# Stick-breaking attention: weights from two sigmoids and a reversed running product instead of a log-exp chain

## What was changed

ACT now reads the scores out of PSUM itself and takes two sigmoids, of -z into `left` and of z into `beta`. DVE sets the masked part of `left` to one (`max` with the new mask `upto`) and of `beta` to zero (`keep`), runs the reversed scan over `left` as a product, and multiplies `beta` by the product shifted by one column. PE turns `beta` and frees the score banks on `s_beta`. Both tiles exist twice (u even, u odd), and ACT takes the sigmoids of turn u+1 before it copies the turned weights of turn u. The gates of pairs 4 to 7 are one sigmoid from PSUM into `sg`; those of pairs 0 to 3 stay as they were. Two table loads are added on ACT: the sigmoid table ahead of pair 4, and the exp/ln table again after the merge.

```
+            def gate_direct(it, c):
+                act.wait_ge(g_mm, 2 * it + c + 1)
+                act.activation(sg[:, bass.ds(2 * it + c, 1), :], ps[:, 5 + c:6 + c, :], ACT.Sigmoid).then_inc(g_exp, 1)
+            def break_sticks(j, it, u):
+                W = P * (TT - u)
+                for a in range(2):
+                    act.wait_ge(score, 8 * it + 2 * u + a + 1)
+                    if u >= 2:
+                        act.wait_ge(pt_mm, 8 * it + 2 * u + a - 3)
+                    act.activation(left[u % 2][:, a, 0:W], ps[:, a, 0:W], ACT.Sigmoid, scale=-1.0).then_inc(s_left, 1)
+                    act.activation(beta[u % 2][:, a, 0:W], ps[:, a, 0:W], ACT.Sigmoid).then_inc(s_beta, 1)
...
-                        for a in range(2):
-                            act.wait_ge(s_z, 8 * j + 2 * u + a + 1)
-                            act.activation(wa[:, a, 0:W], wb[:, a, 0:W], ACT.Abs).then_inc(s_abs, 1)
...
-                            act.activation(wc[:, a, 0:W], wb[:, a, 0:W], ACT.Exp).then_inc(s_prob, 1)
+                    elif u == 0:
+                        break_sticks(j, it, 0)
                     if u == 0:
...
+                                gate_direct(it, c)
+                    if not fox and u < TT - 1:
+                        break_sticks(j, it, u + 1)
...
+            act.preload_act_table(ACT.Sigmoid)
             with act.Fori(0, PAIRS - 1) as j:
                 attend(j, j + PAIRS, False, False)
...
+            act.preload_act_table_set(EXP_LN)
...
                     else:
+                        L, B = left[u % 2], beta[u % 2]
+                        marks, kept = [], []
                         for a in range(2):
-                            dve.wait_ge(score, 8 * it + 2 * u + a + 1)
-                            dve.tensor_copy(wb[:, a, 0:W], ps[:, a, 0:W]).then_inc(s_z, 1)
...
+                            dve.wait_ge(s_left, 8 * j + 2 * u + a + 1)
+                            marks.append(own.mark(dve.tensor_tensor(L[:, a, dg], L[:, a, dg], upto[:], ALU.max)))
+                            dve.wait_ge(s_beta, 8 * j + 2 * u + a + 1)
+                            kept.append(own.mark(dve.tensor_tensor(B[:, a, dg], B[:, a, dg], keep[:], ALU.mult)))
                         for a in range(2):
                             own.wait(marks[a])
+                            rev = L[:, a, 0:W][:, ::-1]
+                            marks[a] = own.mark(dve.tensor_tensor_scan(
+                                rev, rev, zero[:, :].to_broadcast([P, W]), 1.0, ALU.mult, ALU.add))
                         for a in range(2):
+                            own.wait(kept[a])
                             own.wait(marks[a])
-                            dve.tensor_tensor(wb[:, a, dg], wb[:, a, dg], smask[:], ALU.add).then_inc(s_um, 1)
+                            dve.tensor_tensor(B[:, a, 0:W - 1], B[:, a, 0:W - 1], L[:, a, 1:W],
+                                              ALU.mult).then_inc(s_prob, 1)
```

More of the change, by code:

```diff
@@ L115, in build @@
         wc = at("wc", r[2] + 8 * KB, [P, 2, S])
+        wide_, narrow_ = 2 * S * 4, 2 * 384 * 4
+        left = [at("left0", r[2], [P, 2, S]), at("left1", r[2] + wide_, [P, 2, 384])]
+        beta = [at("beta0", r[2] + wide_ + narrow_, [P, 2, S]), at("beta1", r[2] + 2 * wide_ + narrow_, [P, 2, 384])]
         negf = at("negf", r[2] + 12 * KB, [P, 2, S])
@@ L181, in build @@
         keep = sm("keep", [P, P])
-        smask = sm("smask", [P, P])
+        upto = sm("upto", [P, P])
         tri = sm("tri", [P, P], BF16)
@@ L271, in build @@
         f_prob = sem("f_prob")
[L272 to L275, removed]
+        s_left = sem("s_left")
+        s_beta = sem("s_beta")
         s_prob = sem("s_prob")
@@ L516, in _ @@
                                pattern=[[-1, P]], channel_multiplier=1).then_inc(consts, 1)
-            pool.affine_select(out=smask[:], in_=smask[:], compare_op=ALU.is_gt, fill=-BIG, base=0,
-                               pattern=[[-1, P]], channel_multiplier=1).then_inc(consts, 1)
+            pool.affine_select(out=upto[:], in_=upto[:], compare_op=ALU.is_ge, fill=0.0, base=0,
+                               pattern=[[1, P]], channel_multiplier=-1).then_inc(consts, 1)
             pool.affine_select(out=tri[:], in_=tri[:], compare_op=ALU.is_gt, fill=0.0, base=0,
@@ L674, in attend @@
                                            accum_out=rs[:, 0, 2 * u + a:2 * u + a + 1]).then_inc(f_exp, 1)
-                    else:
-                        for a in range(2):
-                            act.wait_ge(s_z, 8 * j + 2 * u + a + 1)
-                            act.activation(wa[:, a, 0:W], wb[:, a, 0:W], ACT.Abs).then_inc(s_abs, 1)
[L679 to L689, removed]
-                            act.activation(wc[:, a, 0:W], wb[:, a, 0:W], ACT.Exp).then_inc(s_prob, 1)
-                    if u == 0:
-                        gate_exp(it, 0)
-                        gate_exp(it, 1)
+                    elif u == 0:
+                        break_sticks(j, it, 0)
+                    if u == 0:
+                        for c in range(2):
+                            if fox:
+                                gate_exp(it, c)
+                            else:
+                                gate_direct(it, c)
+                    if not fox and u < TT - 1:
+                        break_sticks(j, it, u + 1)
                     if u == 2:
-                        logs = gate_ln(own, it)
+                        if fox:
+                            logs = gate_ln(own, it)
                         if not last:
                             copy_vt(it + 2)
-                    if u == 3:
+                    if u == 3 and fox:
                         own.wait(logs)
@@ L893, in _ @@
             dve.wait_ge(f_out, 16)
-            OWN = {True: 8 + 8 + 8, False: 32}
+            OWN = {True: 8 + 8 + 8, False: 24}
             def attend(j, it, fox, last):
@@ L949, in attend @@
                             own.wait(marks[a])
[L950 to L956, removed]
@@ L957, in attend @@
-                        for a in range(2):
-                            own.wait(marks[a])
-                            dve.tensor_tensor(wb[:, a, dg], wb[:, a, dg], smask[:], ALU.add).then_inc(s_um, 1)
+                            dve.tensor_tensor(B[:, a, 0:W - 1], B[:, a, 0:W - 1], L[:, a, 1:W],
+                                              ALU.mult).then_inc(s_prob, 1)
                     dve.wait_ge(pt_mm, 8 * it + 2 * u + 2)
@@ L996, in _ @@
             dve.wait_ge(upf_rd, KT)
-            dve.wait_ge(g_ok, LAST + 1)
+            dve.wait_ge(g_exp, 2 * (LAST + 1))
             for k in range(KT):
@@ L1246, in attend @@
             def attend(j, it, fox, last):
-                read = f_read if fox else s_z
+                read = f_read if fox else s_beta
                 def scores(u):
@@ L1259, in turn @@
                     i = TT - 1 - u
+                    prob = wc if fox else beta[u % 2]
                     for a in range(2):
@@ L1262, in turn @@
                         for s in range(i + 1):
-                            mm = pe.transpose(ps[:, 2 + a, s * P:(s + 1) * P], wc[:, a, s * P:(s + 1) * P], ident[:])
+                            mm = pe.transpose(ps[:, 2 + a, s * P:(s + 1) * P], prob[:, a, s * P:(s + 1) * P], ident[:])
                         mm.then_inc(pt_mm, 1)
```

5 lines of the change are left out of this document (2 added, 3 removed).

## The computation

```
z = einsum('bhqd,bhkd->bhqk', qb, kf) * scale
strict = s_pos[None, :] < t_pos[:, None]
log_one_minus_beta = where(strict, log_sigmoid(-z), 0.0)
suffix = cumsum(log_one_minus_beta, axis=3, reverse=True) - log_one_minus_beta
a = where(strict, exp(log_sigmoid(z) + suffix), 0.0)
out = a v
...
merged = sigmoid(g_fox) * up_fox + sigmoid(g_sb) * up_sb
```

## Where the time went without the edit

| | |
|---|---|
| median of 3 runs | 1057.54 us (1056.95 to 1057.78) |
| span of the profiled execution | 1055.4 us |
| PE, DVE, ACT, POOL busy | 86%, 37%, 23%, 18% |
| four FoX pairs | to 214.3 us of the span |
| stick-breaking pairs 4, 5, 6 | 214.3 to 345.4 us |
| pair 7 | 345.4 to 394.7 us |
| merge, output projection, norm, routing | to 510 us |
| experts | 510 to about 1022 us |

### One profiled run, no edit

The page is one execution under the profiler, slowest core; times in us unless marked ns, Lnnn a source line. Parts: engine busy times, 40 slices in busy tenths (PEclk is TensorE's granted clock), DMA queues, the critical chain, the costliest instruction groups (busy, mean ns, idle before and its releaser), DMA issues.

```text
span 1055.4 us, 15139 instructions
## 1 busy us (share of the span) xinstructions
PE 911.9 (86%) x5750; PEld 608.3 (58%) x5750; DVE 385.3 (37%) x849; ACT 246.6 (23%) x491; POOL 190.1 (18%) x134
## 2 busy tenths in 40 slices
PE   2889999998989998696699898989888798888684
PEld 2567877876767646585566565655554455544331
DVE  7575545555646456765511102020110200101006
ACT  2424435456455442211100001000100001001012
POOL 5413133223122124467000000000000000000013
PEclk9999999999999998899799899999999999999998
DMA  8162326421243511506799999999999999999935
GB/s 221 38 203 80 79 79 196 122 71 50 61 138 105 218 29 66 165 1 231 289 383 385 368 389 398 395 397 398 393 397 395 395 397 393 397 398 393 394 98 194
DMA packets 141201, 258.57 MB, mean 245 GB/s; under 512 B 9592, under 2 KB 50568, under 8 KB 141040
## 3 DMA queue, kind: packets, MB, share of 16 engines
q1 hardware_dynamic: 135856, 248.71, 65.4%
q10 hardware_dynamic: 4032, 5.18, 1.4%
q0 software_dynamic: 1280, 4.23, 1.2%
HBM read 250.82 MB, written 15.68 MB: 253 GB/s over the span
## 4 chain that ended last, share of the span: by engine, by line
PE 47%; SPq 29%; DVE 12%; issue 5%; DMA 3%; ACT 3%; POOL 0%; DVEq 0%; ACTq 0%; POOLq 0%
SPq L434 17%; SPq L438 11%; PE ps L1464 8%; PE ps L1227 5%; PE ps L1229 5%; PE ps L1228 5%; PE ps L1434 4%; PE ps L1496 4%; PE ps L1255 3%; PE ps L1291 3%; DMA ring<-in_w_dram 2%; PE ps L1263 2%; PE ps L1348 2%; PE ps L1349 2%; PE ps L1350 2%
## 5 line engine op out<-in xcount | busy, mean ns | idle before, releaser
L1464 PE MATMUL ps<-ring,xg 128*64 128x256 f32 x2048 | 237.0, 388 | 30.3 <-DMA ring<-in_w_dram 29.2
L1464 PEld LDWEIGHTS ps<-ring,xg 128*64 128x64 f32 x2048 | 148.8, 140 | 127.5 <-DMA ring<-in_w_dram 43.8
L1152 DVE TENSOR_TENSOR hm<-silu,ps 128x256 f32<-128x256 f32 x32 | 13.5, 422 | 383.6 <-PE ps L1464 383.6
L1434 PE MATMUL ps<-oh,parts 128*128 128x256 bf16 (+2 forms) x960 | 100.6, 263 | 25.1 <-DVE oh L1114 25.1
L1434 PEld LDWEIGHTS ps<-oh,parts 128*128 128x128 bf16 x960 | 78.9, 103 | 45.3 <-DVE oh L1114 22.1
L581 POOL DMA_INDIRECT yg<-y_by_slot,destu x8 | 7.7, 957 | 524.1 <-SPq L487 522.0
L789 ACT ACTIVATE ysb<-ps 128x512 f32<-128x512 f32 x32 | 19.1, 597 | 287.6 <-PE ps L1496 287.6
L1227 PE MATMUL ps<-hT_hi,w_lo 128*128 128x512 f32 x192 | 77.1, 402 | 0.0
L549 POOL TENSOR_TENSOR w_lo<-w_raw,w_hi 128x1024 fp32r<-128x1024 f32 x21 | 50.8, 2418 | 145.8 <-ACT w_hi L604 145.8
L1229 PE MATMUL ps<-hT_hi,w_hi 128*128 128x512 f32 x192 | 75.1, 391 | 0.0
L1228 PE MATMUL ps<-hT_lo,w_hi 128*128 128x512 f32 x192 | 75.0, 390 | 0.0
(11 more groups left out here) (222 smaller groups left out, 1267.3 us busy)
## 6 DMA issues: line engine op xcount, KB each, us to landing
ring<-in_w_dram SPq DMA_DIRECT2D x80, 2048.0 KB, 19.8
w<-in_w_dram SPq DMA_DIRECT2D x16, 2048.0 KB, 19.8
w_raw<-in_w_in_dram SPq DMA_DIRECT2D x24, 512.0 KB, 3.9
g_raw<-in_w_in_dram SPq DMA_DIRECT2D x16, 512.0 KB, 4.0
wout<-in_w_out_dram SPq DMA_DIRECT2D x1, 4096.0 KB, 13.1
y_by_slot<-ysb ACTq DMA_DIRECT2D x64, 64.0 KB, 4.8
h<-in_x_dram SPq DMA_DIRECT2D x4, 512.0 KB, 5.3
negf<-forget_sums SPq DMA_DIRECT2D x8, 256.0 KB, 4.3
```

Of the source, the lines that this page charges most:

```text
L1434: mm = pe.matmul(ps[:, dk // 2, (dk % 2) * 256 + cols.start:(dk % 2) * 256 + cols.stop], parts[:, c, t, dk * P:(dk + 1) * P], oh[:, t, col ...
L1464: mm = pe.matmul(ps[64 * half:64 * half + 64, 4 + c, 0:256], xg[:, k, q * CAP:(q + 1) * CAP], w[:, k * FE + half * 256:k * FE + half * 256 ...
```

## Expected

PE's progress was taken to bound the attention, its waits making stick-breaking pairs longer than FoX pairs. Pairs 4 to 6 save 16.56 us, so the span goes from 1055.4 to 1038.8, plus 2.1 about 1041.0 us; range 1038.5 to 1045.5.

## Timing with the edit

The kernel now needs 1.8% less time.

The changed kernel took 1038.88 us (median of 4 runs, 1038.06 to 1041.70), the kernel before beside it 1057.66 us (4 runs). The ratio is 0.9822, with a 95% interval of 0.9805 to 0.9838.

The account below looks back on a forecast made before the run.

Parts of the forecast that it names:

- The floor: Pairs 4 to 6: each falls to a FoX pair's 38.17 us, 131.07 becoming 114.51 us, saving 16.56 us.
- The named waits: PE in pairs 4 to 6: 6.1 us for the weights' last exp and 4.7 us for ACT's copy should near zero.
- The clock term: Heads of pairs 5 and 6: 1.7 us each lost at a mean clock of 0.66, together 3.4 us.
- DVE's chain: Copy of turned weights to new weights, all on DVE: 3.76 us in turn 1, 2.95 us in turn 2.
- The hold by POOL: A POOL subtraction delays a DVE operation by 1.9 us; once per turn still leaves the weights early by 0.6 to 1.2.
- Sigmoids out of PSUM: ACT, turn 1: four sigmoids of 0.47 us, 1.9 us together (ends 0.9 and 3.8), costing nothing.
- Table loads: Two loads on ACT, ahead of pair 4 and in an 11.42 us wait: 1.283 us each, covered, costing nothing.
- Pair 7: PE waits for no weights there, as the up-projection separates its turns: 0 taken, between 0 and 0.5 us saved.
- What lies around the span: 2.1 us added to the forecast span of 1038.8 us to give a time of about 1041.0.
- waits that stay: Rival 1: DVE's chain late in turn 1 or 3, 8 us of gain lost, about 1049, or 1045 with half; chance 0.13.
- The loads of the experts: Rival 2: expert loads bound to something other than the attention, so the gain vanishes, 1057.5 us; chance 0.02.
- The routing: Rival 3: sigmoids round otherwise, a ninth expert group is loaded, 66 us more, 1107 us; chance 0.02.

Follow-up runs that it names:

- second profile: Both kernels run and profiled again with no edit: the kernel before 1058.31 us, ratio to itself 1.0005; the changed kernel 1040.61 us, ratio 0.9831.
- late_sigmoids: Changed kernel with turn u+1's sigmoids on ACT behind the copy of turn u's weights and the split after it: 1041.28 us, ratio 0.9833.
- weights_only: Changed kernel with the gates of pairs 4 to 7 by exp, ln, exp again and two table loads per pair: 1043.61 us, ratio 0.9865.
- the repetition: The changed kernel run again with no edit: 1040.61 us, ratio 0.9831.
- late_gate: Kernel before with the gates' last exp moved behind turn 3's copy and split on ACT in stick-breaking pairs: 1049.26 us, ratio 0.9906.
- gates_only: Kernel before with only the gates of pairs 4 to 7 as one sigmoid from PSUM, two table loads per pair: 1049.12 us, ratio 0.9919.
- pad2: Changed kernel with two needless DVE multiplications of 512 columns in turns 1 to 3 of pairs 4 to 7: 1043.26 us, one run.
- pad5: Changed kernel with five needless DVE multiplications of 512 columns in turns 1 to 3 of pairs 4 to 7: 1070.78 us, one run.

## Looking back

### Why the prediction was right, and where it was off

- **The floor.** "The FoX pair is what a pair costs when PE never waits": 38.17 us was forecast, 38.35, 38.35 and 38.24 were measured. The saving in pairs 4 to 6 was 16.1 us against 16.56. The missing 0.4 us I put down to the waits for DVE's copy of k at the pairs' heads; no run shows it apart.
- **The named waits** of 10.8 us fell to 0.7, and the clock was 1.00 throughout. The clock term of 3.4 us was right for the profile it was read from; the second profile of the same kernel had about 1.8 us less of it inside the three pairs and one slow head in pair 7.
- **DVE's chain.** The four masks took 0.8 us for 0.96, and the product's scan, where POOL does not hold it, 1.79 for two of 384 columns (late_sigmoids) against 1.80 for the sum's. So the product costs what the sum costs, and the upper bound of twice that fell. The multiplication took 0.99 for 1.00. The hold by POOL took 2.2 us where 1.9 was assumed, and it struck in turns 1 and 2, not in 3. Margins of 1.0, 1.2 and 0.6 us were forecast, with a bound for the last; 1.1, 1.3 and 3.6 were measured. By the rule of the Trainium skill in "SBUF — State Buffer", in "SBUF: two separate sides", the scan can be held as well, and this case's trace agrees: 3.95 us for 1.80.
- **Sigmoids out of PSUM** took 0.48 us each of 384 columns, and one starts 0.38 after the other. 0.47 was taken, and by late_sigmoids their place did not matter for the time.
- **Table loads.** 1.283 us each, both covered. In weights_only the exp before a load ends at 270.75 and the sigmoid behind it starts at 272.06, so a switch cost 1.3 us there. "ScalarE: Activation LUTs", in "What ACT_TABLE_LOAD costs", of the Trainium skill puts it at 2.66 us with its drain; the measurement decides, and it says 1.3.
- **Pair 7.** 0 to 0.5 us was given; from its scores to its last product it went from 48.92 to 48.58 us. In the second profiles it went from 50.6 to 48.5, as its head was slow before. The profile that the prediction was read from has pair 7's head at full clock.
- **What lies around the span** was mis-sized. I took 2.1 us as the median less the span. In every execution listed with both numbers the time is 1.5 to 1.6 us above the span (1038.06 and 1036.5). So the execution of 1055.4 us was very likely the one of 1056.95, the fastest of three, and the other 0.5 us is what it lay below the median. The forecast of the median is the same by either reading.
- **The rest.** 710.0 us within 2 was forecast from pair 7's scores to the end: 708.2 and, in the second profile, 710.2. The 2 us that the first result lay below the forecast are in these stages and ahead of pair 4, and went away in the repetition, whose median is 1040.6.
- **What the argument lacked.** I named two mechanisms for the waits and did not weigh them. The gate's 1.04 us at the end of a pair, a line of the prediction, carries about half of what the change brings by the times of late_gate and gates_only, and less by the profile of late_gate (4.6 us of 16.1 in pairs 4 to 6).

The rivals: waits that stay needed only 1.1 us more of DVE's time per turn, and pad2 (by its length) and weights_only (by its waits) show that they then come. The loads of the experts followed the attention, as the stage table shows. The routing was unchanged: 2048 matmuls for the experts in the page after as before.

### What to carry to other kernels

Where the same list of work on the limiting engine runs at two speeds in two loops, the faster loop is the floor of the other, and the difference is nearly the whole stake. Before rewriting a chain of functions, look at what stands in the queue of the engine at its end: moving one 1 us instruction off that place gave 0.9906 (0.9889 to 0.9922), by the times about half of the rewrite's gain. And read the margin left as carefully as the wait removed; here it is 1.1 us, and a scan that a neighbour can hold for 2.2 us is in it.

### What the hardware showed

- Waits cost more than their length. In pad5, 16.3 us of PE's waits came with 8.4 us of lost clock.
- A table switch in ScalarE's stream cost 1.3 us from the end of one function to the start of the next.
- The slow stretches of the clock fall on other places in another execution of the same kernel, at the same waits: 131.07 and 129.17 us for the same three pairs, with spans of 1055.4 and 1055.6.
- Of POOL's subtraction and DVE's operation, the one that starts second is lengthened. In the changed kernel DVE's two scans start 0.2 us ahead of the subtraction (268.26 and 268.48), which takes 2.92 us for 2.4, and the second scan is then held. In late_sigmoids the subtraction starts first (269.34, the mask 269.68), takes 2.40 us, and the mask takes 2.22 for 0.28.
